# A Strassen projection on one core: gating, merge and operand sums move from GpSimd to VectorE, and three of four weight sums are made by adding transfers

### What is the reference?

```python
D_MODEL = 2048; D_GM = 1024; D_NSA = 1024; D_FF = 8192
def merge_ffn(x, o_a, o_b, g_a, g_b, w_proj_gmlp, w_proj_nsa, w_out, g_mlp_norm, w_up, w_down):
    mix = jax.nn.sigmoid(g_a) * (o_a @ w_proj_gmlp) + jax.nn.sigmoid(g_b) * (o_b @ w_proj_nsa)
    x = x + mix @ w_out
    hm = rmsnorm(x, g_mlp_norm)
    return x + jnp.square(jax.nn.relu(hm @ w_up)) @ w_down
```

### Which lines change?

GpSimd's multiplications by the gates, its additions of the merge and its subtractions for operands become instructions of VectorE, placed between the splits of the next pair. From pair 12 on, three of the four weight sums are made by transfers that GpSimd issues and that read a block of weights from HBM a second time and add it to what lies in SBUF; VectorE keeps one sum of four. So that all these sums are additions, operands and products change their signs, some of them by a scale of -1 in ScalarE's copy. The order of ScalarE's and VectorE's work within a pair is changed as well.

```diff
+N_SUMMED = 12
...
+        self.loaded_sums, turn = n >= N_SUMMED, n - N_SUMMED
+        if self.loaded_sums:
+            self.sums = 4 * N_SUMMED + turn
+            self.s1, self.s3, self.s4 = 32 * turn + 16, 32 * turn + 32, 16 * turn + 16
...
+                a12_read = (1, (ff_lo, p.e + 2)) if p.loaded_sums else (1, (ff_sum, p.sums + 4))
+                a21_read, rest = (2, (ff_lo, p.e + 4)), ((0, (ff_lo, p.e + 5)), (3, (ff_lo, p.e + 7)))
+                order = (a12_read, a21_read) if p.loaded_sums else (a21_read, a12_read)
+                for n, (signal, count) in order + rest:
...
                 if k in (0, 1, 6):
                     act.wait_ge(ff_loaded[{0: 0, 1: 1, 6: 3}[k]], 16 * (p.n + 1))
+                elif not p.loaded_sums:
+                    act.wait_ge(ff_sum, p.sums + {2: 2, 3: 3, 4: 1, 5: 4}[k])
+                elif k == 2:
+                    act.wait_ge(ff_sum, p.sums + 1)
+                elif k == 5:
+                    act.wait_ge(wide_summed, p.s4)
                 else:
-                    act.wait_ge(ff_sum, p.sums + {2: 2, 3: 3, 4: 1, 5: 4}[k])
+                    act.wait_ge(low_summed, p.s1 if k == 3 else p.s3)
                 act.wait_ge(*(free or (ff_used, p.last_free(k))))
                 run(st_ring(True, p.ring(k)), st_source(p, k), ACT.Copy).then_inc(ff_hi, 1)
...
-                run(st_quarter(p, (0, 1, 3, 2)[k]), st_bank(p, 1 if k == 2 else 0), ACT.Copy).then_inc(ff_copied, 1)
+                run(st_quarter(p, (0, 1, 3, 2)[k]), st_bank(p, 1 if k == 2 else 0), ACT.Copy,
+                    scale=1.0 if k < 2 else -1.0).then_inc(ff_copied, 1)
...
-                steps.did(dve.tensor_tensor(f[:, 0:2, :], x[:, 1:4:2, :], x[:, 0:2, :], ALU.subtract))
-                steps.did(dve.tensor_tensor(f[:, 2, :], x[:, 3, :], f[:, 0, :], ALU.subtract))
-                dve.tensor_tensor(f[:, 3, :], x[:, 2, :], f[:, 2, :], ALU.subtract).then_inc(st_src, 1)
+                steps.did(dve.tensor_tensor(f[:, 0:2, :], x[:, 0:4:3, :], x[:, 1:2, :].to_broadcast([P, 2, HT]), ALU.subtract))
+                steps.did(dve.scalar_tensor_tensor(f[:, 2, :], f[:, 0, :], -1.0, x[:, 3, :], ALU.mult, ALU.subtract))
+                dve.scalar_tensor_tensor(f[:, 3, :], f[:, 2, :], -1.0, x[:, 2, :], ALU.mult, ALU.subtract).then_inc(st_src, 1)
...
                 if n == 0:
                     dve.wait_ge(ff_loaded[2], 16 * (p.n + 1))
                     dve.wait_ge(ff_lo, p.e + 1)
-                    dve.tensor_tensor(a11, a11, a21, ALU.subtract).then_inc(ff_sum, 1)
+                    dve.tensor_tensor(a11, a11, a21, ALU.add).then_inc(ff_sum, 1)
                 if n == 1:
                     dve.wait_ge(ff_loaded[3], 16 * (p.n + 1))
                     dve.wait_ge(ff_sum, p.sums + 1)
-                    dve.tensor_tensor(st_sum[:, :], a22, a11, ALU.subtract).then_inc(ff_sum, 1)
+                    dve.tensor_tensor(st_sum[:, :], a22, a11, ALU.add).then_inc(ff_sum, 1)
                 if n == 2:
                     dve.tensor_tensor(a21, a21, a22, ALU.add).then_inc(ff_sum, 1)
                 if n == 3:
                     dve.wait_ge(ff_sum, p.sums + 2)
                     dve.wait_ge(ff_lo, p.e + 3)
-                    dve.tensor_tensor(st_sum[:, :], a12, st_sum[:, :], ALU.subtract).then_inc(ff_sum, 1)
+                    dve.tensor_tensor(st_sum[:, :], a12, st_sum[:, :], ALU.add).then_inc(ff_sum, 1)
+
+            def first_sum(p):
+
+                if not p.loaded_sums:
+                    return st_sums(p, 0)
+                dve.wait_ge(ff_lo, Pair(p.n - 1).e + 6)
+                dve.wait_ge(ff_loaded[0], 16 * (p.n + 1))
+                dve.wait_ge(low_summed, p.s1)
+                dve.tensor_tensor(st_sum[:, :], w_raw[:, 2, :], w_raw[:, 0, :], ALU.add).then_inc(ff_sum, 1)
...
+            def other_operand(dst, x, y, count):
+
+                dve.scalar_tensor_tensor(dst, x, -1.0, y, ALU.mult, ALU.subtract).then_inc(mix_src, 1)
+                dve.wait_ge(mix_src, count)
+
+            def gm_t2():
+                dve.wait_ge(ff_used, Pair(N_ST - 1).used + 2)
+                other_operand(gm_part(a_f, T2), quadrant(u_t, T1), quadrant(u_t, B22), GM_T2)
...
+            def gate(p, t_):
+
+                dve.wait_ge(g_loaded[p.part % 2], 16 * (p.part // 2 + 1))
+                dve.wait_ge(ff_read, p.read + 3)
+                if t_ == 1:
+                    dve.wait_ge(ff_c21, p.c21 + 1)
+                y = st_out(p, t_)
+                dve.tensor_tensor(y, y, gate_part(p, t_), ALU.mult).then_inc(gated, 1)
+
+            def merge(p, t_):
+
+                dve.wait_ge(gated, KP + 2 * p.part + t_ + 1)
+                y = st_out(p, t_)
+                dve.tensor_tensor(y, y, mix_a[p.q][:, t_:4:2, :], ALU.add).then_inc(b_mixed, 1)
...
+                if p.part > 4:
+                    gate(old, 0)
+                    merge(old, 0)
...
+                    if p.part > 4:
+                        gate(old, 1)
+                        merge(old, 1)
...
-                    st_sums(Pair(p.n + 1), 0)
+                    first_sum(Pair(p.n + 1))
...
+            gate(p, 0)
+            merge(p, 0)
             for c in range(2, CH):
                 lo((U_OUT // 2, 0), c)
-            dve.wait_ge(ff_c21, p.c21 + 1)
-            dve.wait_ge(ff_read, p.read + 2)
-            dve.wait_ge(g_loaded[p.part % 2], 16 * (p.part // 2 + 1))
-            steps.did(dve.tensor_tensor(st_out(p, 1), st_out(p, 1), gate_part(p, 1), ALU.mult))
-            dve.wait_ge(b_mixed, N_PROJ - 2)
-            dve.tensor_tensor(st_out(p, 1), st_out(p, 1), mix_a[p.q][:, 1:4:2, :], ALU.add).then_inc(end_mixed, 1)
+            gate(p, 1)
+            merge(p, 1)
...
-            def subtracted(dst, x, y, count):
-                pool.tensor_tensor(dst, x, y, ALU.subtract).then_inc(mix_src, 1)
-                pool.wait_ge(mix_src, count)
-
-            for n in range(N_ST - 1):
-                for p in range(2):
-                    gate_half(M_ST + n, p, st_out(Pair(n), p))
-                if n == N_ST // 2:
-                    pool.wait_ge(u_mixed, NH)
-                    pool.wait_ge(aux3_read, 4 * NH)
-                    for src, count in ((u_t, GM_T1), (q_t, NSA_T1)):
-                        subtracted(quadrant(src, T1), quadrant(src, T1), quadrant(src, B11), count)
+            def low_sum(p, n):
+
+                if n == 1:
+                    if p.n > N_SUMMED:
+                        pool.wait_ge(low_summed, Pair(p.n - 1).s3)
+                    pool.wait_ge(ff_loaded[2], 16 * (p.n + 1))
+                else:
+                    pool.wait_ge(ff_sum, p.sums + 1)
+                    pool.wait_ge(ff_lo, p.e + 1)
+                to = 2 if n == 1 else 0
+                pool.dma_start(w_raw[:, to, :], t["w_st"][4 * p.n + (3 if n == 1 else 2)], accum_op=ALU.add
+                               ).then_inc(low_summed, 16)
+
+            def wide_sum(p):
+
+                pool.wait_ge(ff_lo, p.e + 3)
+                pool.dma_start(st_sum[:, :], t["w_st"][4 * p.n + 1], accum_op=ALU.add).then_inc(wide_summed, 16)
...
-            def gated(p, t_):
-                if t_ == 0:
-                    pool.wait_ge(g_loaded[p.part % 2], 16 * (p.part // 2 + 1))
-                    pool.wait_ge(ff_read, p.read + 3)
-                else:
-                    pool.wait_ge(ff_c21, p.c21 + 1)
-                y = st_out(p, t_)
-                carry(nc.gpsimd)
-                steps.did(pool.tensor_tensor(y, y, gate_part(p, t_), ALU.mult))
-                if p.phase:
-                    pool.tensor_tensor(y, y, mix_a[p.q][:, t_:4:2, :], ALU.add).then_inc(b_mixed, 1)
-
...
+            for n in range(N_SUMMED - 1, N_PAIRS):
+                p, old, to = Pair(n), Pair(n - 1), Pair(n + 1)
+                if p.loaded_sums:
+                    wide_sum(p)
+                if p.part < 0:
+                    gate_half(M_ST + n - 1, 0, st_out(old, 0))
...
+                if p.part > 4 and p.part < N_PROJ - 1:
+                    pool.wait_ge(gated, KP + 2 * p.part)
+                    load_gates(to)
+                if p.part < N_PROJ - 1:
+                    low_sum(to, 1)
...
+                if p.part < N_PROJ - 1:
+                    low_sum(to, 3)
...
```

More of the change, by code:

```diff
@@ L134, in base_of @@
 def base_of(g, k):
-    first = N_PAIRS * U_COUNTS[k]
+    first = 4 * N_SUMMED + N_PAIRS - N_SUMMED if COUNTS[k] == "sums" else N_PAIRS * U_COUNTS[k]
     return first if whole(g, 0) else BODY_TOTAL[k] * g + (first + FIRST_TOTAL[k] - BODY_TOTAL[k])
@@ L600, in build @@
         mix_src, mix_hi, mix_lo = st_src, st_hi_made, st_ready
-        mix_lo_pool, b_mixed, end_mixed = sem("mix_lo_pool"), sem("b_mixed"), sem("end_mixed")
-        b_split = act_hi
+        b_mixed, b_split, gated = sem("b_mixed"), act_hi, xs_scaled
+        low_summed, wide_summed = sem("low_summed"), sem("wide_summed")
         x_in_loaded = [sem(f"x_in_loaded{n}") for n in range(2)]
@@ L723, in build @@
```

(231 more changed lines are left out.)

### What did one profiled run look like?

The page is one execution under the profiler, slowest core; times in us unless marked ns, Lnnn a source line. Parts: engine busy times, 40 slices in busy tenths (PEclk is TensorE's granted clock), DMA queues, the critical chain, the costliest instruction groups (busy, mean ns, idle before and its releaser), DMA issues. The chain is left out here.

```text
span 2631.3 us, 56723 instructions
## 1 busy us (share of the span) xinstructions
PE 2585.1 (98%) x21295; PEld 2552.8 (97%) x21295; DVE 2066.6 (79%) x2891; ACT 1450.2 (55%) x2441; POOL 571.7 (22%) x668
## 2 busy tenths in 40 slices
PE   9999999999999978899999999999999999999998
PEld 9999999999999978899999999999999999999998
DVE  6455646668778789875588888888888888988888
ACT  6445436556545545432256666666665666666666
POOL 2001350001212264443301221211211212112113
PEclk9999999999999999899999999999999999999999
DMA  6633552123433433434425766756657657566568
GB/s 210 203 109 121 169 161 76 58 79 111 143 125 121 141 133 109 141 118 137 139 93 145 182 147 166 172 140 168 161 149 175 151 158 180 142 170 164 146 166 181
DMA packets 125209, 378.96 MB, mean 144 GB/s; under 512 B 14130, under 2 KB 15794, under 8 KB 124816
## 3 DMA queue, kind: packets, MB, share of 16 engines
q1 hardware_dynamic: 69328, 245.36, 27.8%
q0 software_dynamic: 52576, 126.25, 22.3%
q10 hardware_dynamic: 3168, 5.45, 0.6%
HBM read 292.29 MB, written 91.00 MB: 146 GB/s over the span
## 5 line engine op out<-in xcount | busy, mean ns | idle before, releaser
L2906 DVE TENSOR_TENSOR w_lo<-w_raw,w_hi 128x1024 fp32r<-128x1024 f32 x351 | 428.5, 1223 | 105.5 <-ACT w_hi L2013 104.5
L2013 ACT ACTIVATE w_hi<-w_raw 128x1024 fp32r<-128x1024 f32 x352 | 370.9, 1062 | 201.2 <-PE aux L1447 71.6
L1447 PE MATMUL aux<-at_t,w_hi 128*128 128x260 f32 x2016 | 368.2, 282 | 0.2 <-DVE w_lo L2906 0.2
L2190 DVE TENSOR_TENSOR w_lo<-w_raw,w_hi 128x512 fp32r<-128x512 f32 x216 | 158.3, 736 | 253.0 <-ACT w_hi L1592 252.3
L1511 PE MATMUL aux<-fb_mid,w_hi 128*128 128x260 f32 x1920 | 352.5, 284 | 1.4 <-DVE w_lo L2906 1.1
L1447 PEld LDWEIGHTS aux<-at_t,w_hi 128*128 128x128 f32 x2016 | 310.4, 188 | 0.4 <-DVE w_lo L2906 0.4
L1592 ACT ACTIVATE w_hi<-w_raw 128x512 fp32r<-128x512 f32 x216 | 135.2, 628 | 314.4 <-PE mm L1000 292.9
L1511 PEld LDWEIGHTS aux<-fb_mid,w_hi 128*128 128x128 f32 x1920 | 294.9, 188 | 2.7 <-DVE w_lo L2906 1.3
L1447 PE MATMUL aux<-at_t,w_lo 128*128 128x260 f32 x1008 | 284.2, 282 | 0.0
L1511 PE MATMUL aux<-fb_mid,w_lo 128*128 128x260 f32 x960 | 270.5, 282 | 0.0
L1511 PE MATMUL mm<-fb_mid,w_hi 128*128 128x260 f32 x1440 | 263.9, 282 | 0.0
(11 more groups left out here) (600 smaller groups left out, 7020.7 us busy)
## 6 DMA issues: line engine op xcount, KB each, us to landing
w_raw<-in_w_ff SPq DMA_DIRECT2D x256, 512.0 KB, 3.7
out_y_t<-y_mid POOLq DMA_DIRECT2D x120, 520.0 KB, 7.9
w_raw<-in_w SPq DMA_DIRECT2D x110, 512.0 KB, 3.7
w_raw<-in_w_st SPq DMA_DIRECT2D x88, 512.0 KB, 4.4
g_in<-merge_d POOLq DMA_DIRECT2D x8, 1040.0 KB, 7.0
merge_d<-z POOLq DMA_DIRECT2D x18, 260.0 KB, 3.7
st_f<-in_x_p POOLq DMA_DIRECT2D x8, 520.0 KB, 4.5
pages<-in_cache_cmp POOLq DMA_DIRECT2D x16, 256.0 KB, 4.3
```

Of the source, the lines that this page charges most:

```text
L1447: last = pe.matmul(dst, w, at_of(j)[:, e:e + HT], start=FRESH[b] and j == 0 and part == 0, stop=j == KP - 1 and part == 2, skip_group_chec ...
L2013: run(hi_of(p, k), source(p, k), ACT.Copy).then_inc(ff_hi, 1)
L2190: dve.tensor_tensor(w_lo[:, c, :], raw(u, c), w_hi[:, c, :].bitcast(F32), ALU.subtract).then_inc(lo_split, 1)
L2906: dve.tensor_tensor(lo_of(p, k), source(p, k), hi_of(p, k).bitcast(F32), ALU.subtract).then_inc(ff_lo, 1)
```

### What were the times without the change?

| | |
|---|---|
| median of three runs | 2630.81 us |
| the profiled execution's own time | 2632.79 us |
| its span in the trace | 2631.3 us |
| TensorE busy, whole span | 2585.1 us (98%) |
| VectorE busy, whole span | 2066.6 us (79%) |
| ScalarE busy, whole span | 1450.2 us (55%) |
| GpSimd busy, whole span | 571.7 us (22%) |
| mean granted TensorE clock | 0.992 of full speed |

### Faster or slower?

New time over old: 0.9856, so faster.

The kernel after takes 2592.76 us, the median of four runs (2589.15 to 2596.71), against 2630.95 us for the kernel before on the same chip. The ratio is 0.9856, with a 95% interval from 0.9839 to 0.9873. It is 38.2 us faster, and the forecast was 2592 us.

What follows compares the result with a forecast made beforehand. TensorE was taken to bound the kernel except in the projection's eight pairs, where VectorE set the pace; of 55 us lost there, 12 to 18 us would stay, a gain near 39 us, giving 2592 us, range 2578 to 2615 us.

Steps and rivals of the forecast that it cites:

- What set the pace: Projection's eight pairs, 925 to 1150 us: VectorE, busy 201.56 of 225 us, sets the pace and TensorE loses about 55 us.
- The main cause: Same stretch: VectorE stands still while GpSimd computes, about 2.1 us for each of some 26 large operations, making 55 us.
- VectorE's new load: Same stretch: 202 - 55 + 36 - 29, about 154 us, below TensorE's 170 us, so TensorE takes the pace back.
- What does not return: 12 to 18 us of the 55 us kept back for adding-transfer chain waits, the stage's edges and some lowered clock.
- The step that was too large: Eight pairs of the projection: three sums removed from each, 24 at 1.23 us, take 29 us off VectorE.
- The way to the other side: Adding transfers into SBUF land in 12 us or more; chain takes 30 us a pair against 28; kernel near 2645 us.
- The expectation written for the kernel without adding transfers: Four sums on VectorE: its load about 175 + 29 - 1 us, stage 8 to 18 us longer, kernel 2600 to 2611 us.

### Why was the prediction right?

**What set the pace.** The prediction held that TensorE lost about 55 us in the projection's eight pairs, because VectorE set the pace there. That stood. The size: with the three adding transfers of a pair cut to an eighth, TensorE was busy for all of 925 to 1100 us and the kernel took 2576.9 us, 54.7 us under the 2631.7 us that the kernel before took beside it. The pace: with nothing changed in the kernel before but three of VectorE's four weight sums, cut to 8 columns, and GpSimd at work as ever, it took 2604.0 us, 27.7 us less.

**The main cause.** It held that VectorE stands still while GpSimd computes, some 2.1 us for each of 26 large operations, and that taking GpSimd's arithmetic away speeds the kernel up. This is the cause of the measured gain. With nothing changed in the kernel before but GpSimd's gate multiplications and merge additions, cut to one column, it took 2594.1 us instead of 2631.7 us, 37.5 us less; the whole change gave 38.2 us. With that work moved to VectorE but no adding transfer in the kernel, it took 2594.0 us. In the whole change VectorE's low parts (the subtractions that give the rounded-off rest of a weight block) went from a mean of 1683 ns to 1221 ns with no change to them. In the timelines of the kernel before, the VectorE instruction that meets a gate multiplication of GpSimd ends 1.1 us after it, having stood still for about 2.3 us; an addition of 8 columns took 2.40 us in that place and 0.15 us elsewhere. Beside these rows stands the Trainium skill, "SBUF — State Buffer", section "Who interferes with whom": VectorE's second SBUF input and GpSimd's reads go through one shared interface, held for a whole instruction, so that an instruction of VectorE with one input in PSUM is not held up. The trace agrees, 0.68 us for such an addition beside a GpSimd operation of 2.40 us.

**VectorE's new load.** VectorE's busy time in the stage was forecast at 154 us, after 36 us of added work and 29 us of removed sums. Counted to the 1430 matmuls that the kernel before ran between 925 and 1150 us, reached here at about 1112 us, it is 139.6 us to 1100 us and some 8.5 us more (12.3 us at the 17.19 of 25 us of the slice from 1100 us), an estimate of 148 us. The moved multiplications take 1233 ns each, as the estimate of 1.24 us had it; the standing still was booked low, at 2.1 us an operation where the timelines show 2.3 us.

**What does not return.** The forecast kept back 12 to 18 us, mostly for the chain of loading one weight block (a21), adding another (a22) into it by a transfer and making VectorE's sum, with 4.4 + 7.9 = 12.3 us for load and addition. Measured, the adding transfers as a whole cost 15.8 us, and the first of each pair alone 10.9 us: with that one cut to an eighth the kernel took 2581.9 us instead of 2592.8 us. The plain load had slowed to 6.4 us and the adding one took 5.6 us, medians that make 12.0 us together. The two parts were off in opposite directions, and the sum was right partly by that luck. The allowance counted stage edges and a lowered clock as well. The granted clock did fall, to 0.86 between 1050 and 1075 us, but it came with the chain's waits: with the transfers short it was 1.00 throughout, and the edges cost nothing either.

**The step that was too large.** The removal of three sums in four was booked as 29 us off VectorE, needed to bring it below TensorE's 170 us. That reading credits the adding transfers with a part of the gain, and they have none: with all four sums on VectorE again and no adding transfer, the kernel took 2594.0 us against 2592.8 us. Almost free of their cost, cut to an eighth, they would bring 17 us (2594.0 to 2576.9 us); at full size they take 15.8 us of that back. The expectation written for the kernel without adding transfers, 2600 to 2611 us, was wrong. It put the 29 us of VectorE's sums on top of a time that already held the 16 us of waiting for those transfers, although without them that waiting is gone.

**The way to the other side.** The kernel was to end near 2645 us if the adding transfers took 12 us or more. They took 5.6 us (into the loaded blocks) and 6.9 us (into the sum). The gate loads did slow, from 7.0 to 10.0 us, without reaching that price. The 30 us a pair that this way was given do not come out of the chain's own terms: 4.4 + 12 + 6 to 7 are 22 to 23 us, and the rest, left to the gate loads, has no figure of its own.

### What carries over to other kernels?

When one shape of VectorE instruction shows two durations, lay its timeline beside GpSimd's: if the long ones end just after GpSimd's, moving GpSimd's arithmetic to VectorE can lower VectorE's own load, since 1.2 us of work replaces about 2.3 us of standing still. A transfer that adds in place of an instruction trades busy time for a chain (load, land, add, land, use); where weights must come at TensorE's pace, count that chain against the time between two uses of the buffer. Measure the parts of a bundled change one by one, since here one part gives all of the gain and another gives 17 us and takes 16.

### What was not expected of the hardware?

In the kernel after, the adding transfers of 512 KB into SBUF landed in 5.6 and 6.9 us (medians), about as fast as plain loads of the same size in the same stretch (6.4 us) and ahead of the 7.9 us that the additions of 520 KB into HBM took in the kernel before. With the first one of each pair cut to 64 KB, it landed in 2.7 us beside whole ones of 5.8 us, so by an estimate from these two figures more than 2 us of its time do not depend on its size. GpSimd's multiplication of 128x1040 has two lengths: 3.4 us where it first waits for an instruction of VectorE with both inputs in SBUF, and, in the kernel with three weight sums cut to 8 columns, 2.40 us where VectorE is at an addition with one input in PSUM.
